# Last gate unit, second norm and the end of a one-core decoder step, reordered and rebuilt

## The diff under test

- The last gate unit goes over its weight rows chunk by chunk over all three column tiles, so that rows of `h` that are done with are overwritten by the hi and lo parts of the branches' inputs while the unit is still running; the branches take these pairs in a new order.
- In the second norm the last unit's squares go from ScalarE straight into the matmul with ones; sums, power, diagonal and spread come half a unit or more sooner, and the products and splits of `h2` are put on other steps. The samples' part goes from GpSimd to VectorE.
- At the end the last three blocks of 88 tokens share one norm: squares are summed by channel rows as the rows become ready, the gain is multiplied in by rows, most of the transposes stand ahead of the last products, and ScalarE and VectorE each scale one half of a block.
- The first norm's second modulation rows are turned a unit sooner, two of its whole values are made by ScalarE, and the first `w_up` loads come two units sooner. The first `w_down` pieces use other buffers of the five.

The diff, cut to its core:

```diff
...
+def down_place(k):
+    return (0, 2, 1, 3, 4)[k % 5]
...
-Y_AT = [len(TURNS) - 1 - k for k in (10, 9, 8, 6, 4, 3, 2, 1, 0)]
+Y_AT = [len(TURNS) - 1 - k for k in (10, 9, 8, 7, 6, 5, 3, 2, 1)]
+ROW_AT = {len(TURNS) - 1 - k: j for k, j in ((11, 0), (10, 2), (9, 4), (8, 6), (3, 1), (2, 3), (1, 5))}
+ROWS = [0, 2, 4, 6, 1, 3, 5, 7]
+LAST_A, LAST_B = (1, 3, 6), (7, 4, 5)
...
-H2_H = [(0, x) for x in (X11, X12, X22, X21, T1, T2, T3, T4)] + [(1, x) for x in (X11, T1, X22, T3, T2, X21, T4)]
-H2_DVE = {2: (("mul", 0, X11), ("mul", 0, X12)), 3: (("mul", 0, X22), ("mul", 0, X21)), 4: (("sum", 0, T1), ("sum", 0, T3)),
-          5: (("sum", 0, T2), ("sum", 0, T4)), 6: (("low", 0, X11), ("low", 0, X12)), 7: (("low", 0, X22), ("low", 0, X21))}
-F2_DVE = {0: (("low", 0, T1),), 1: (("low", 0, T2),), 2: (("low", 0, T3),), 3: (("low", 0, T4), ("mul", 1, X11)), 4: (("mul", 1, X12), ("mul", 1, X22)),
-          5: (("mul", 1, X21), ("sum", 1, T1)), 6: (("sum", 1, T3), ("sum", 1, T2)), 7: (("low", 1, X11),), 8: (("low", 1, T1),), 9: (("low", 1, X22),),
-          10: (("low", 1, T3),), 11: (("sum", 1, T4), ("low", 1, T2)), 12: (("low", 1, X21),), 13: (("low", 1, T4),)}
-H2_ACT = {2: (("shift", 0, X11), ("shift", 0, X12)), 3: (("shift", 0, X22), ("shift", 0, X21)), 5: (("high", 0, X11), ("high", 0, X12)),
-          6: (("high", 0, X22), ("high", 0, X21)), 7: (("high", 0, T1),)}
-F2_ACT = {0: (("high", 0, T2),), 1: (("high", 0, T3),), 2: (("high", 0, T4),), 3: (("shift", 1, X11),), 4: (("shift", 1, X12), ("shift", 1, X22)),
-          5: (("shift", 1, X21),), 6: (("high", 1, X11),), 7: (("high", 1, T1),), 8: (("high", 1, X22),), 9: (("high", 1, T3),), 10: (("high", 1, T2),),
-          11: (("high", 1, X21),), 12: (("high", 1, T4),)}
+H2_H = [(0, x) for x in (X11, X12, X21, X22, T1, T2, T3, T4)] + [(1, x) for x in (X11, T1, X22, T2, T3, X21, T4)]
+H2_DVE = {2: (("mul", 0, X12), ("mul", 0, X22)), 3: (("mul", 0, X21),), 4: (("sum", 0, T1), ("sum", 0, T3)),
+          5: (("sum", 0, T2), ("low", 0, X11)), 6: (("low", 0, X12), ("sum", 0, T4)), 7: (("low", 0, X21), ("low", 0, X22))}
+F2_DVE = {0: (("low", 0, T1),), 1: (("low", 0, T2),), 2: (("low", 0, T3),), 3: (("mul", 1, X11), ("mul", 1, X12)),
+          4: (("mul", 1, X22), ("mul", 1, X21), ("samples", 1, None)), 5: (("low", 0, T4),), 6: (("sum", 1, T1),), 7: (("sum", 1, T3), ("sum", 1, T2)),
+          8: (("low", 1, X11),), 9: (("low", 1, T1),), 10: (("low", 1, X22),), 11: (("sum", 1, T4), ("low", 1, T2)), 12: (("low", 1, T3),),
+          13: (("low", 1, X21),), 14: (("low", 1, T4),)}
+H2_ACT = {2: (("shift", 0, X11),), 3: (("shift", 0, X12), ("shift", 0, X22)), 4: (("shift", 0, X21), ("high", 0, X11)),
+          5: (("high", 0, X12), ("high", 0, X21)), 6: (("high", 0, X22),), 7: (("high", 0, T1),)}
+F2_ACT = {0: (("high", 0, T2),), 1: (("high", 0, T3),), 2: (("high", 0, T4),), 3: (("shift", 1, X11),), 4: (("shift", 1, X12),), 5: (("shift", 1, X22),),
+          6: (("shift", 1, X21),), 7: (("high", 1, X11),), 8: (("high", 1, T1),), 9: (("high", 1, X22),), 10: (("high", 1, T2),), 11: (("high", 1, T3),),
+          12: (("high", 1, X21),), 13: (("high", 1, T4),)}
+B_FIRST = {6: (0, 1), 7: (2,)}
+def acc_at(m):
+    tok, j, n = m // 16, m % 16 // 2, m % 2
+    return 14 * tok + 2 * j + n + 1
+LAST_GATE = (0, 4, 1, 5, 2, 6, 3, 7)
+S_ORDER = (0, 1, 2, 4, 5, 6, 3, 7)
...
-                if k in (1, 2, 4):
+                if k in (2, 4):
                     pair_rows(k // 2 + 1)
                 for s in range(2):
+                    if (k, s) == (0, 1):
+                        pair_rows(1)
                     if k == 0:
                         pe.wait_ge(w_lo_done, s + 1)
                     if s == 0:
                         last = mm3(psum[:, 3 * s + t, 0:TW[t]], weights(s)[0][:, k, :], weights(s)[1][:, k, :], h_hi[:, k, cols(t)], h_lo[:, k, cols(t)], k == 0, k == DK - 1)
                         if k == DK - 1:
                             last.then_inc(ready[3 * s + t], 1)
-                        if (s, t) == (0, 0) and k in (1, 2, 4):
+                        if (k, s, t) == (0, 1, 0):
+                            pair_turn(1)
...
+            def last_gate(i, u):
+                whi, wlo = weights(u)
+                for t in range(3):
+                    wait(pe, free[t], take(t, ("g", u, t)))
+                for n, k in enumerate(LAST_GATE[:6]):
+                    for t in range(3):
+                        last = mm3(psum[:, t, 0:TW[t]], whi[:, k, :], wlo[:, k, :], h_hi[:, k, cols(t)], h_lo[:, k, cols(t)], n == 0, False)
+                    last.then_inc(gate_left, 1)
+                    if n == 1:
+                        turn_probs(i, 1)
+                    if n == 3:
+                        weigh(i)
+                for t in range(3):
+                    for k in LAST_GATE[6:]:
+                        last = mm3(psum[:, t, 0:TW[t]], whi[:, k, :], wlo[:, k, :], h_hi[:, k, cols(t)], h_lo[:, k, cols(t)], False, k == LAST_GATE[7])
+                    last.then_inc(ready[t], 1)
+                last_of[u] = ("g", u, 2)
...
+                if i == BLK - 1:
+                    last_gate(i, u + 1)
+                    continue
...
-                pe.wait_ge(acc_done, 16 * tok + 16)
+                pe.wait_ge(acc_done, 14 * tok + 14)
+                pe.wait_ge(sq_done, 16 * tok + 16)
                 wait(pe, free[6], take(6, ("ss2", tok)))
                 for b in range(6):
-                    last = mm(psum[0:SB, 6, b:b + 1], acc2[:, b * SB:(b + 1) * SB], ones[:, 0:1], start=True, stop=True)
+                    mm(psum[0:SB, 6, b:b + 1], acc2[:, b * SB:(b + 1) * SB], ones[:, 0:1], start=True, stop=False)
+                    last = mm(psum[0:SB, 6, b:b + 1], sq_t[:, b // 3, b % 3 * SB:(b % 3 + 1) * SB], ones[:, 0:1], start=False, stop=True)
...
-                        token_sums(0)
-                    if tok and j == 2:
-                        spread2(0)
                     whi, wlo = weights(u)
                     for n in range(2):
+                        if (tok, j, n) == (1, 0, 1):
+                            token_sums(0)
+                        if (tok, j, n) == (1, 1, 1):
+                            spread2(0)
...
+                        if (n, m) == (1, 0):
+                            token_sums(1)
+                        if (n, m) == (2, 0):
+                            spread2(1)
...
-            copied(("f", N_STEPS - 1, 1))
-            for y in range(9, 12):
-                turn_back(y, 4 + 2 * (y % 2))
+                if e == len(TURNS) - 2:
+                    pe.wait_ge(row_g_done, 6)
+                    for r in range(3):
+                        if r == 2:
+                            pair(6, "last_a")
+                        for j in range(4):
+                            turn_row(r, j, LAST_A[r])
+            ss_bank = 2 - bank
+            wait(pe, free[ss_bank], take(ss_bank, "last_ss"))
+            pe.wait_ge(row_acc_done, 7)
+            for r in range(3):
+                last = mm(psum[0:SB, ss_bank, r:r + 1], row_acc[:, r * SB:(r + 1) * SB], ones[:, 0:1], start=True, stop=True)
+            last.then_inc(lss_done, 1)
+            pe.wait_ge(row_g_done, 7)
+            for r in range(3):
+                if r == 1:
+                    pair(4, "last_b")
+                for j in range(4, 7):
+                    turn_row(r, j, LAST_B[r])
+            pe.wait_ge(row_sq_done, 8)
+            wait(pe, free[bank], take(bank, "last_ss7"))
+            for r in range(3):
+                last = mm(psum[0:SB, bank, r:r + 1], row_sq[:, 1, r * SB:(r + 1) * SB], ones[:, 0:1], start=True, stop=True)
+            last.then_inc(lss_done, 1)
+            pe.wait_ge(row7_in, 1)
+            for r in range(3):
+                turn_row(r, 7, LAST_B[r]).then_inc(turned_done, 1)
...
+            def row_square(j):
+                k = ROWS.index(j)
+                if j % 2 == 0:
+                    freed(("f", DOWN[1, 5, j // 2], 0))
+                else:
+                    freed(("f", DOWN[1, 6, j // 2], 1))
+                wait(act, row_acc_done, k - 1)
+                x = x1[:, j, 2 * HB:3 * HB]
+                fn(row_sq[:, k % 2, :], x, ACT.Square).then_inc(row_sq_done, 1)
+                if j == 0:
+                    act.wait_ge(fc_in, 16)
+                if j != 7:
+                    fn(x, x, ACT.Copy, scale=fin_col[:, j:j + 1]).then_inc(row_g_done, 1)
...
+            def branch_hi(k):
+                if k % 4 == 3:
+                    there(last_of[W_AB - 1])
+                else:
+                    act.wait_ge(gate_left, LAST_GATE.index(k % 4) + 1)
+                hi, src = (a_hi[:, k, :], z[:, U0 + k, :]) if k < 4 else (o_hi[:, k - 4, :], z[:, Q0 + k - 4, :])
+                fn(hi, src, ACT.Copy).then_inc(s_hi_done, 1)
...
-                fn(a_hi[:, k, :], z[:, U0 + k, :], ACT.Copy).then_inc(s_hi_done, 1)
+            branch_hi(0)
+            pt_copy(BLK - 1, 1)
+            branch_hi(1)
```

(154 more changed lines are left out.)

83 lines of the change are left out of this document (42 added, 41 removed).

## The program it belongs to

```python
def rms_norm(x, g):
    y = x * lax.rsqrt(jnp.mean(x * x, axis=-1, keepdims=True) + RMS_EPS)
    return y * g

def block(x, c, ...):                       # one layer, D_MODEL 1024, D_FF 4096
    mod = (jax.nn.silu(c) @ w_ada + b_ada)[:, None, :]
    sh1, sc1, gt1, sh2, sc2, gt2 = jnp.split(mod, 6, axis=-1)
    h = rms_norm(x, g1) * (1 + sc1) + sh1
    u, q, k, v, ga, gb = jnp.split(h @ w_in, IN_SPLITS, axis=-1)
    a = pool_mix(u, ...)                    # causal means over 2, 4, 8, 16 rows, per-group map, scale
    o = attn_fn(q, k, v, sinks)             # window 128, 8 heads on 2 key/value heads
    merged = jax.nn.sigmoid(ga) * (a @ w_a) + jax.nn.sigmoid(gb) * (o @ w_b)
    x = x + gt1 * (merged @ w_out)
    h2 = rms_norm(x, g2) * (1 + sc2) + sh2
    x = x + gt2 * (jnp.square(jax.nn.relu(h2 @ w_up)) @ w_down)
    return x                                # and the rolling buffers

# 1024 prompt tokens with one c, and 8 x 4 sample tokens with a c of their own each
# y = rms_norm(x, final_g) for both
```

## Where the time went without the edit

| what | before |
| --- | --- |
| time, median of 3 (lowest to highest) | 1319.77 us (1319.3 to 1321.25) |
| the profiled execution | 1318.88 us, span 1317.1 us |
| TensorE matmuls (PE) busy | 1278.0 us, 97% of the span |
| weight loads (PEld) busy | 1248.4 us, 95% |
| VectorE (DVE) busy | 819.6 us, 62% |
| ScalarE (ACT) busy | 571.4 us, 43% |
| GpSimd (POOL) busy | 189.1 us, 14% |
| granted TensorE clock, mean | 0.993 |

### Profiler output for the unedited kernel

One profiled execution on the slowest core, in us unless ns is written; L12 is line 12 of the kernel. 1 busy time (PEld: TensorE's weight loads), 2 busy tenths in 40 slices (PEclk: granted clock), 3 DMA queues, 4 the chain that ended last, 5 costly groups with the idle time before them and its releaser, 6 DMA issues. The chain is left out here.

```text
span 1317.1 us, 24641 instructions
## 1 busy us (share of the span) xinstructions
PE 1278.0 (97%) x10185; PEld 1248.4 (95%) x10185; DVE 819.6 (62%) x1222; ACT 571.4 (43%) x984; POOL 189.1 (14%) x186
## 2 busy tenths in 40 slices
PE   6999999999999999998999999999999999999996
PEld 5899999999989999998889999999999999999996
DVE  7611446654333655347798877676768885688864
ACT  5322323454443633326666655555553434334332
POOL 1000100000000122222423332322320000000001
PEclk9999999999999999999999999999999999999999
DMA  9988422222222543543335554535398756676533
GB/s 308 317 275 277 152 65 66 72 86 71 66 66 74 175 132 102 153 141 111 94 121 156 163 161 154 164 123 158 122 335 250 250 179 234 213 222 207 181 129 100
DMA packets 238556, 211.59 MB, mean 161 GB/s; under 512 B 16145, under 2 KB 219797, under 8 KB 233565
## 3 DMA queue, kind: packets, MB, share of 16 engines
q1 hardware_dynamic: 237580, 209.66, 50.3%
q10 hardware_dynamic: 865, 0.36, 0.1%
HBM read 161.97 MB, written 49.04 MB: 160 GB/s over the span
## 5 line engine op out<-in xcount | busy, mean ns | idle before, releaser
L542 PE MATMUL psum<-xh,b_hi 128*128 128x264 f32 x908 | 257.9, 284 | 5.9 <-DVE b_lo L1658 3.6
L544 PE MATMUL psum<-xh,b_lo 128*128 128x264 f32 x908 | 257.9, 284 | 0.0
L543 PE MATMUL psum<-xl,b_hi 128*128 128x264 f32 x908 | 256.5, 282 | 0.0
L542 PE MATMUL psum<-dh,e_hi 128*128 128x264 f32 x896 | 255.3, 285 | 1.1 <-DVE e_lo L1658 1.0
L543 PE MATMUL psum<-dl,e_hi 128*128 128x264 f32 x896 | 254.0, 283 | 0.0
L544 PE MATMUL psum<-dh,e_lo 128*128 128x264 f32 x896 | 253.9, 283 | 0.0
L542 PE MATMUL psum<-h_hi,w_hi 128*128 128x384 f32 (+1 forms) x624 | 208.7, 334 | 5.2 <-DVE h_lo L1387 2.4
L543 PE MATMUL psum<-h_lo,w_hi 128*128 128x384 f32 (+1 forms) x624 | 202.1, 324 | 0.0
L544 PE MATMUL psum<-h_hi,w_lo 128*128 128x384 f32 (+1 forms) x624 | 201.9, 324 | 0.0
L542 PEld LDWEIGHTS psum<-xh,b_hi 128*128 128x128 f32 x908 | 170.5, 188 | 7.7 <-DVE b_lo L1658 4.9
L543 PEld LDWEIGHTS psum<-xl,b_hi 128*128 128x128 f32 x908 | 170.6, 188 | 0.0
(11 more groups left out here) (295 smaller groups left out, 2384.2 us busy)
## 6 DMA issues: line engine op xcount, KB each, us to landing
down_raw<-in_w_down_dram SPq DMA_DIRECT2D x72, 512.0 KB, 5.6
dr<-ff_scratch SPq DMA_DIRECT2D x28, 1056.0 KB, 8.3
up_raw<-in_w_up_dram SPq DMA_DIRECT2D x76, 256.0 KB, 3.8
ff_scratch<-st SPq DMA_DIRECT2D x64, 264.0 KB, 3.4
ada_p<-in_w_ada_dram SPq DMA_DIRECT2D x8, 2048.0 KB, 9.7
ff_scratch<-st SPq DMA_DIRECT2D x32, 396.0 KB, 3.5
w_raw<-in_w_in_dram SPq DMA_DIRECT2D x22, 512.0 KB, 5.2
gates_scratch<-g_out SPq DMA_DIRECT2D x16, 528.0 KB, 3.2
```

Source lines behind the costliest of these rows:

```text
L542: mm(out, whi, rhi, start=first, stop=False)
L543: mm(out, whi, rlo, start=False, stop=False)
L544: return mm(out, wlo, rhi, start=False, stop=last)
```

## Measured

Faster: a run takes 1.5% less time than it did.

The changed kernel takes 1299.7 us (median of 4 runs, 1299.35 to 1300.58), against 1319.73 us of the kernel before on the same chip: ratio 0.9847, 95% interval 0.983 to 0.9864, 20.0 us less. The profiled spans are 1317.1 us before and 1297.6 us after, 19.5 us apart.

What follows compares the result with a forecast made beforehand. TensorE, busy 97% of the span, was taken to bound the kernel; only its waits and the slow clock after them could be won. Terms 4 + 6 + 2 + 2.5, about 14.5 us, less 1 for new waits: 1306 us, range 1299 to 1314.

Steps and rivals of the forecast that it cites:

- two waits of TensorE, 2.8 and 5.6 us: Signs at the last gate unit and second norm: TensorE waits, each stretch at granted clock 0.96, about 1.6 us lost each.
- the second norm of the first token half: Output weight split comes late as engines wait for chain links; moving each link half a unit ahead gains about 6 us.
- Last gate unit: End of the gate stage: ending the unit chunk by chunk lets the eight hi/lo pairs be made under it, about 4 us.
- Plain units: Earlier weight loads help against TensorE's 3.6 us wait for low weight halves, but VectorE gets more work; 1 us gained.
- The way to a slower kernel that the prediction feared: Plain units: fuller VectorE delays TensorE 0.8 us in some 20 steps, 16 us, giving 1322 us; slower 0.05.
- First norm and weight places: Reordering of the first norm and of the weight places: 1 us gained together.
- End: Last blocks: transposes ahead, one shared norm for three blocks, scaling by two engines; 8.6 instead of 11.2 us, about 2.5 gained.
- New waits: No place named: 1 us taken off the summed gain for waits the change might add.

## Afterwards

### Why the prediction was right in direction and range, and what it had wrong

The measured 1299.7 us lie at the lower edge of the predicted 1299 to 1314 us; 13.5 us were forecast, 20.0 came. The direction was read rightly from two waits of TensorE, 2.8 and 5.6 us, each in 40 us with a mean granted clock of 0.96: both are gone, and the clock there is 1.00. The size was not. Between the two traces the forecast is too small by 2.6 us in each of two terms, the second norm and the first norm with the weight places, and by 1.4 us in the plain units; it is too large by 1.7 us at the end, and 1 us taken off was not needed. For the second norm the reason given was wrong, and part of the first norm's gain goes with a clock that differs from run to run. That the sum still fell into the range, by 0.7 us, is partly luck.

- **Main cause: the second norm of the first token half, during the second half's output projection, 8.6 of the 19.5 us between the two spans.** The prediction gave it 6 us and said that the split of the output weights came late because the engines wait for sums, power, diagonal and copies, and that moving each link ahead hides this. That step failed. What held the split was list order: ScalarE made eight shifts of `h2` (scale by the gain, add a modulation row), 4.10 us, ahead of the high part of the next weights, twice, and TensorE stood 3.97 and 1.66 us and then ran for a while at the lower clock. With only those shifts put behind the next split in the old kernel, the time fell by 7.4 us (ratio 0.9944) and the stage from 58.14 to 50.80 us; the changed kernel has 49.53 us. With the norm's chain (sums, power, diagonal, spread, copies) left early and the old order of products, shifts and splits put back in the changed kernel, the stage takes 57.43 us, so the early chain alone is worth 0.7 us, and the time is 8.4 us above the changed kernel. The Trainium skill says on its page "PSUM — Partial Sum Buffer", section "Engine vs sequencer instructions", that the queues of ScalarE, VectorE and GpSimd are strictly first in, first out. The trace agrees: the weight split began at 599.17 us, as the eighth shift ended, and in the run with the order turned it began at 591.38 us, before the first.
- **A smaller wait in the same stage, 1.64 us at the first plain step, was not in the sum.** It ends with VectorE's last gated add, and is a wait for PSUM banks (the accumulators that the matmuls write): with the plain units begun at other banks it is gone. In the old kernel this is given back at once: 1312.26 us with shifts and banks against 1311.07 us with the shifts alone, since TensorE then waits 0.7 us for GpSimd's sums and the clock falls.
- **Last gate unit: 4 us forecast, 4.1 us found** (2.61 in gates and attention, 1.46 in the branches). With this part put back alone, the wait of 2.8 us returned but the low clock did not, and the two stages grew by 2.62 and 0.36 us. So 2.6 us are shown to be the wait. About 1.1 us of the rest is, by estimate, the low clock: the branches took 94.60 to 94.69 us in three traces where it followed the wait, and 93.50 us in this one. That this part of the change is what keeps the clock up is not shown.
- **Plain units (the first feed-forward steps, on the first token half): 1 us forecast, 2.4 us found, with the up products behind them.** The waits there fell from 3.6 to 1.9 us (low parts of the up weights) and from 0.7 to 0.2 us (low parts of `h2`), 2.2 us together. Earlier loads, spread tables and the samples' move were not told apart. The way to a slower kernel that the prediction feared, a fuller VectorE that TensorE follows at every step, did not come: VectorE's busy time in the fullest 40 us of this part fell from 39.27 to 38.18 us.
- **First norm and weight places: 1 us forecast together, 3.6 us between the two traces.** The 1.0 us wait for low weight parts at the change to the down products is gone. The start is 2.63 us shorter in this pair of traces, and a wait of 2.4 us for `h` is gone; but the same old start took 124.07, 126.43 and 127.62 us in three traces and the new one 122.67, 122.80, 123.80 and 124.78 us in four, and these lengths go with the granted clock. Where it was 1.00 from 20 to 70 us the start took 124.07 us before and 122.67 and 122.80 us after, 1.3 to 1.4 us less; the old starts at 0.93 took 126.43 and 127.62 us, the new one 124.78 us. So some 1.3 to 2.8 us are the start's gain at equal clock, and its exact size stays open.
- **End: 2.5 us forecast, 0.8 us found.** The terms were right as far as they went: from last product to last scaling 6.3 us instead of 11.05, less about 2.1 us of transposes that now stand ahead of it (the down stage grew by 1.14 us although it lost the wait of 1.0 us). That leaves 2.6 us. The prediction mentioned that the last stores come closer together, and gave that no price. It costs 1.8 us: the tail behind the last scaling grew from 3.9 to 5.7 us, and with two of the three stores cut to one row it was 3.8 us.
- **New waits: 1 us was taken off.** One came at the start: TensorE's wait for the load of the modulation weights grew from 0.8 to 3.6 us in this pair of traces. It is contained in the start's 2.63 us, so nothing is to be taken off the sum for it.

### What to carry to other kernels

When TensorE waits for an operand, follow the producer's own list backwards and look at what stands ahead of that instruction and could stand behind it: here two groups of 4.10 us of work that could wait (behind the split TensorE showed no new wait) stood ahead of a 1.04 us split that TensorE needed next, and turning the order was worth 7.4 us alone. Moving the start of the dependency chain ahead gave only 0.7 us while the order stayed. When several blocks are finished together to shorten the arithmetic of the end, price the stores that then leave together: three of them cost 1.8 to 1.9 us here, of about 2.6 us that the rebuilt end had gained.

### What was not expected of the hardware

- The granted clock after a stand of TensorE does not follow from the length of the stand alone. After 2.81 us at the branches it fell to 0.50 in the kernel before and stayed at 1.00 with the gate unit put back in the changed kernel. It fell after stands of 3.97 us (before) and 3.04 us (old order in the changed kernel), but not after 2.74 us in that same run, where the window from 596 to 598 us shows 1.00. With the shifts turned and the banks moved in the old kernel, it fell (0.79 from 624 to 630 us) around a stand of only 0.73 us, which twelve matmuls of one column followed.
- The start of the program differs by up to 3.55 us between runs of the same instructions (124.07 and 127.62 us to the first attention block), at nearly the same DMA share (1.00 and 0.99 from 20 to 70 us). It goes with the granted clock there: 1.00 in the shorter run, 0.93 in the longer one. The windows of these two (length, busy us and instructions of PE, PEld, DVE, ACT, POOL, then PEclk, DMA share, GB/s):

```profile
20.00:70.00 50.00, 42.23 (x517) 39.20 (x518) 34.25 (x53) 17.92 (x24) 0.02 (x1) 1.00 1.00 306
```

```profile
20.00:70.00 50.00, 42.45 (x450) 39.43 (x449) 34.25 (x54) 17.49 (x24) 0.69 (x1) 0.93 0.99 307
```

Gains of 2 us there need more than one trace, or traces at the same clock.
- Three stores of 352 KB issued within 1.3 us ended 5.7 us after the last scaling, one alone 3.8 us after. The third issue took 1.01 us in place of 0.29.
